# Splitting every tile of the experts' weights into hi and lo

**Profile.** One profiled execution on the slowest core, in us unless ns is written; L12 is line 12 of the kernel. 1 busy time (PEld: TensorE's weight loads), 2 busy tenths in 40 slices (PEclk: granted clock), 3 DMA queues, 4 the chain that ended last, 5 costly groups with the idle time before them and its releaser, 6 DMA issues.

```text
span 710.3 us, 8762 instructions
## 1 busy us (share of the span) xinstructions
PE 653.3 (92%) x3028; PEld 516.9 (73%) x3028; DVE 510.1 (72%) x578; ACT 427.1 (60%) x472; POOL 24.3 (3%) x14
## 2 busy tenths in 40 slices
PE   5999999999998999999979479999999999999993
PEld 4887888878776778888857467767776777677772
DVE  4544687554953548866544648998999899989995
ACT  6444637635752455355454529778877887788770
POOL 0100000400000000000000300000000000000000
PEclk9999999999998999999999769999999999999999
DMA  9945457636332346553186034999799979998941
GB/s 334 342 161 190 147 216 263 239 119 201 110 113 80 115 149 207 181 175 121 34 348 245 0 115 177 350 412 372 290 365 404 364 288 354 410 349 313 348 175 60
DMA packets 61053, 164.04 MB, mean 231 GB/s; under 512 B 4345, under 2 KB 9147, under 8 KB 52828
## 3 DMA queue, kind: packets, MB, share of 16 engines
q1 hardware_dynamic: 56432, 158.81, 61.5%
q10 hardware_dynamic: 4588, 4.80, 2.1%
HBM read 162.53 MB, written 2.64 MB: 233 GB/s over the span
## 4 chain that ended last, share of the span: by engine, by line
PE 65%; DVE 16%; issue 8%; ACT 5%; DVEq 3%; DMA 1%; POOL 0%; ACTq 0%; SPq 0%
PE ps L1439 14%; PE ps L1440 13%; PE ps L1447 13%; DVE w_lo L1219 8%; PE ps L1788 8%; PE ps L1420 4%; PE ps L1770 3%; PE ps L1818 3%; ACT w_hi L758 2%; DVEq L1365 2%; PE ps L1791 1%; PE ps L1582 1%; DVE y_lo L1342 1%; PE ps L1607 1%; DMA w_raw<-in_w_in 1%
## 5 line engine op out<-in xcount | busy, mean ns | idle before, releaser
L892 DVE TENSOR_TENSOR w_lo<-w_raw,w_hi 128x2048 fp32r<-128x2048 f32 (+2 forms) x54 | 118.4, 2211 | 56.3 <-ACT w_hi L498 55.7
L1439 PE MATMUL ps<-w_hi,act_hi 128*128 128x512 f32 (+1 forms) x304 | 120.3, 398 | 1.9 <-ACT w_hi L498 1.9
L1440 PE MATMUL ps<-w_hi,act_lo 128*128 128x512 f32 (+1 forms) x304 | 118.3, 391 | 0.0
L498 ACT ACTIVATE w_hi<-w_raw 128x2048 fp32r<-128x2048 f32 (+2 forms) x54 | 98.9, 1854 | 29.4 <-PE ps L1447 28.7
L1219 DVE TENSOR_TENSOR w_lo<-e_raw,w_hi 128x2048 fp32r<-128x2048 f32 (+2 forms) x48 | 97.4, 2063 | 9.2 <-ACT w_hi L758 9.2
L1219 DVE TENSOR_TENSOR w_lo<-w_raw,w_hi 128x2048 fp32r<-128x2048 f32 (+1 forms) x48 | 99.4, 2107 | 4.8 <-ACT w_hi L758 4.7
L758 ACT ACTIVATE w_hi<-w_raw 128x2048 fp32r<-128x2048 f32 (+1 forms) x48 | 84.3, 1767 | 1.1 <-PE ps L1791 1.0
L758 ACT ACTIVATE w_hi<-e_raw 128x2048 fp32r<-128x2048 f32 (+2 forms) x48 | 82.6, 1728 | 2.4 <-PE ps L1788 1.8
L1788 PE MATMUL ps<-w_hi,xg 128*128 128x512 f32 x236 | 75.0, 436 | 0.3 <-ACT xg L801 0.3
L1447 PE MATMUL ps<-w_lo,act_hi 128*128 128x512 f32 (+1 forms) x304 | 74.1, 386 | 0.0
L1439 PEld LDWEIGHTS ps<-w_hi,act_hi 128*128 128x128 f32 x304 | 58.5, 193 | 16.0 <-issue 4.1
(11 more groups left out here) (311 smaller groups left out, 969.3 us busy)
## 6 DMA issues: line engine op xcount, KB each, us to landing
w_raw<-in_w_in SPq DMA_DIRECT2D x32, 1024.0 KB, 5.4
w_raw<-in_w_expert_gate SPq DMA_DIRECT2D x24, 1024.0 KB, 6.9
e_raw<-in_w_expert_down SPq DMA_DIRECT2D x24, 1024.0 KB, 8.1
w_raw<-in_w_expert_up SPq DMA_DIRECT2D x16, 1024.0 KB, 6.7
e_raw<-in_w_expert_up SPq DMA_DIRECT2D x16, 1024.0 KB, 7.0
e_raw<-in_w_expert_gate SPq DMA_DIRECT2D x8, 1024.0 KB, 9.1
w_raw<-in_w_expert_down SPq DMA_DIRECT2D x8, 1024.0 KB, 7.8
w_raw<-in_w_xkv SPq DMA_DIRECT2D x4, 1024.0 KB, 5.7
```

What stands on the lines that cost most here:

```text
L498: A(bview(w_hi, b, blocks[b].shape), bview(w_raw, b, blocks[b].shape), ACT.Copy).then_inc(hi_done, 1)
L892: V.tensor_tensor(bview(w_lo, b, sh), bview(w_raw, b, sh), f32(bview(w_hi, b, sh)), ALU.subtract).then_inc(lo_done, 1)
L1439: MM(o, xh[:, t0 + k, i * P:(i + 1) * P], wh[:, k], start=first and k == 0, stop=False)
L1440: MM(o, xl[:, t0 + k, i * P:(i + 1) * P], wh[:, k], start=False, stop=False)
```

**Starting point.**

| | before |
|---|---|
| median of 3 runs, us | 708.67 (707.16 to 711.12) |
| profiled execution, us | 712.11 |
| its span, us | 710.3 |
| TensorE busy, us (share) | 653.3 (92%) |
| VectorE busy, us (share) | 510.1 (72%) |
| ScalarE busy, us (share) | 427.1 (60%) |
| DMA, mean GB/s over the span | 231 |

**Reference program.**

```python
logits = (h @ router_w) + router_b                 # 16 experts in 4 groups, top 2 of the best group
...
out = jnp.zeros_like(h)
for e in range(N_EXPERTS):                         # 16
    a = jax.nn.silu(h @ w_gate[e]) * (h @ w_up[e]) # (1024 x 512) each
    out = out + gates[..., e:e + 1] * (a @ w_down[e])  # 512 x 1024
```

**Patch.** The table of raw tiles becomes all zeros. Nine tiles of each group of four experts, 36 over the four groups, are then copied, subtracted and multiplied as the others are; the raw products and the load's wait on the products of those blocks are no longer issued.

```diff
-DIRECT = (0, 0, 0, 1, 1, 1, 2, 1, 1, 1, 1, 0)
+DIRECT = (0,) * 12
```

**Forecast.** The prediction took VectorE to bound the experts' stage: 19.2 us more subtraction less about 5 us filled in its waits gave 14 us slower, near 723 us. It predicted 722 us, range 715 to 728 us.

**Effect.** The edit cost 2.8% of the run time.

| | before | after |
|---|---|---|
| median, us | 709.67 (707.16 to 711.12, 4 runs) | 729.96 (727.58 to 733.77, 4 runs) |
| ratio to before | | 1.0282 (95% interval 1.0242 to 1.0322) |
| profiled execution, us | 712.11 | 727.58 |
| its span, us | 710.3 | 725.8 |
| VectorE busy, us | 510.1 | 529.1 |

The change costs 20.3 us. VectorE's busy time grows by 19.0 us, TensorE's hardly changes.

The account below looks back on a forecast made before the run.

Parts of the forecast that it names:

- The side: Whole kernel: slower by over 0.5%, given a chance of 0.90.
- the engine: Experts' stage, from about 440 us on: VectorE runs out first, busy 59.60 to 61.56 us of each 65 us stretch.
- the price of a tile: VectorE's lo subtraction: 512 more columns per tile, 2286 ns against 1752 ns, 0.534 us a tile, 19.2 us in all.
- ScalarE has room for the longer copies: Experts' stage: ScalarE has 13 to 19 us free in each 65 us stretch, so its longer copies fit.
- two split products cost TensorE no more than one plain one: Experts' products on TensorE: two split ones cost about 0.45 us against 592 ns recorded for a plain one.
- TensorE gains little or nothing: Experts' products: replacing 36 plain products by 72 split ones saves TensorE little or no time.
- they shrink when VectorE falls behind: VectorE's waits for the hi copy in the experts' stage, 6.1 us, get shorter, though not to nothing.
- about 5 us as filled: Experts' stage: about 5 us of VectorE's 16.9 us idle time takes up added subtraction work.
- About 14: Whole kernel: net slowdown of 14 us, from 19.2 us more subtraction less 5 us of filled waits.
- the forecast of 722 us: Whole kernel after the change: predicted 722 us, with a range of 715 to 728 us.
- The rival in which all 16.9 us of VectorE's idle time fill: Experts' stage: only 2.3 us of added subtraction appear, 711 us; chance 0.07 for within 0.5%.

**Why the prediction was wrong.**

**The main cause.** The kernel is slower because VectorE has 36 x 512 more columns to subtract in a stage whose pace it sets. With that longer subtraction alone, all other engines given the same work as before, the experts' stage grew by 20.70 us and the kernel took 735.18 us, more than the full change, which stays unexplained; with the whole change except that subtraction the kernel took 708.88 us against 709.92, ratio 1.0001 (0.9973 to 1.0028). The change itself: +20.65 us in the stage, +20.3 us in the medians.

**What was right.** The side, the engine, and the price of a tile: 2286 - 1752 = 534 ns, 19.2 us for 36 tiles. The Trainium skill, "VectorE: DVE Perf Modes", section "The TRN2 errata", gives (N + 151)/0.96 ns for a float32 `tensor_tensor` addition of N columns; by it an estimate for 512 more columns is 533 ns and for 2048 columns 2291 ns, and the subtractions of these traces agree with 2284 ns. Also right: ScalarE has room for the longer copies, and two split products cost TensorE no more than one plain one. Both were in the kernel that took 708.88 us.

**A reading that was off, without harm.** The prediction set 592 ns for a plain product against about 0.45 us for its two split ones, and concluded that TensorE gains little or nothing. The 36 plain products are 72 records in the trace before, two for each: 24 of `w_raw` with `xg`, and these:

```profile
L1791 PE MATMUL ps<-e_raw,a_st 128*128 128x512 f32 x24 | 11.6, 592 | 0.0
L1791 PE MATMUL ps<-e_raw,xg 128*128 128x512 f32 x16 | 8.2, 592 | 0.0
L1791 PE MATMUL ps<-w_raw,a_st 128*128 128x512 f32 x8 | 4.1, 592 | 0.0
```

On the chain before the change such a pair takes 0.86 us, and 14 split products take 3.25 us, 0.23 us each. By an estimate from these figures TensorE is spared about 0.4 us a tile, some 14 us in all. It bought no time: the kernel with the whole change except the longer subtraction has that gain too, and took what the kernel before took. TensorE does not set the pace here, however busy its records look.

**The step that failed.** The prediction said of VectorE's waits for the hi copy that "they shrink when VectorE falls behind", and took "about 5 us as filled". None were. Those waits are 6.1 us, six times, in the trace before, in the one after, and in those of the three experiments. With five of nine tiles changed the first three groups already grew by 2.65 to 2.71 us, the full price of five subtractions; with nine they grew by 4.67 to 4.79 us.

The traces show why: the wait is no slack beside VectorE's work but a link behind it. Once a group one of VectorE's subtractions releases TensorE's products; after them come the scatter and the gather of the next group's tokens, and only then can ScalarE evict and make the next hi copy, for which VectorE waits. If VectorE is 4.26 us later at the start of this run, the hi copy comes at least as much later: from the point where the chain leaves VectorE to that copy it took 17.42 us before and 17.95 us after, and VectorE then waited 1.23 and 1.25 us for it. So VectorE's idle time did not shrink at all: in the second group of experts it was busy 66.53 of 70.74 us before and 71.31 of 75.53 us after, idle 4.21 and 4.22 us. That this loop causes the constant wait is read from the chain; it was not tried by breaking the loop.

**The term that was missing.** The last group grew by 6.40 us, 1.6 us more than its nine subtractions. The last 16 products, which nothing follows that could hide them, ran partly at half clock. The chain before, then after (start us, length us, what):

```profile
695.44 3.99 PE ps L1788 x16
```

```profile
709.35 5.55 PE ps L1788 x16
```

and the windows around them, before and after (PE busy is the first figure behind the length; the granted clock stands before the DMA share):

```profile
694.00:698.00 4.00, 2.56 (x11) 2.12 (x12) 3.35 (x4) 0.00 (x0) 0.00 (x0) 1.00 0.00 0
```

```profile
708.00:712.00 4.00, 2.65 (x7) 2.08 (x8) 3.27 (x4) 0.00 (x0) 0.00 (x0) 0.68 0.00 0
712.00:716.00 4.00, 2.89 (x11) 1.98 (x9) 0.00 (x0) 1.08 (x2) 0.00 (x0) 0.89 0.00 0
```

5.55 - 3.99 = 1.56 us. This is one execution, and the fall does not follow from the longer subtraction every time: with that alone, the same 16 products took 4.00 us. Over the four runs of the changed kernel the time rises as the mean granted clock falls, from 727.58 us at 0.970 to 733.77 us at 0.963. The sum that fits the profiled execution is 19.2 us without anything filled, and about 1.5 us for the clock at the end: 20.7 us. "About 14" was too low by the 5 us that were taken off, and the forecast of 722 us with its bound of 728 us fell short of 729.96. The rival in which all 16.9 us of VectorE's idle time fill, 711 us, was further off still.

**What to carry to other kernels.**

Before counting an engine's waits as room for more work, follow the chain through them: a wait whose releaser was itself held back by this engine moves along with it and absorbs nothing. An engine that is busy 94% of a stage, as VectorE was here, can already set its pace, and then extra work there costs its whole duration from the first instruction on. The length of one round of a loop, read from an instruction that occurs once a round, tells this more surely than busy shares or spans of single executions: it held the price of five and of nine subtractions to within 0.15 us.

**What was not expected of the hardware.**

TensorE's granted clock fell in the experts' stage when VectorE had more to subtract. Before the change it stood at 1.00 in all four stretches of 65 us; after it, 0.97, with a fall to half (1.2 of 2.4 GHz) in each of the four groups and another in the last products. What the engine did before one of the falls, after the change (stretch and its length in us, then busy us of PE, PEld, DVE, ACT and POOL, the granted clock, DMA share, GB/s):

```profile
540.00:544.00 4.00, 2.06 (x9) 1.19 (x8) 3.69 (x8) 2.99 (x3) 0.00 (x0) 1.00 1.00 381
544.00:548.00 4.00, 3.05 (x9) 2.13 (x8) 4.00 (x3) 3.50 (x4) 0.00 (x0) 0.70 0.65 203
548.00:552.00 4.00, 4.00 (x17) 3.24 (x16) 4.00 (x2) 3.43 (x4) 0.00 (x0) 0.87 0.95 379
```

It was busy 2.06 of 4 us, waiting 1.94 us for VectorE's `a_st` (the activations), waited 0.95 us more for a lo part right after, and then ran at half clock for a while although work was there again. The Trainium skill, "TensorE: Matmul & The Clock Gate", section "Part 1: The HAM clock gate", says that the engine's own activity releases the throttle and that this gate has only two levels; the trace agrees, with windows of 2 us at 0.50 between others at 1.00.

Not every such pause ends in a fall. In the kernel with the whole change except the longer subtraction the clock stood at 1.00 through the stage, this stretch included:

```profile
534.00:536.00 2.00, 0.48 (x2) 0.45 (x3) 1.77 (x5) 2.00 (x2) 0.00 (x0) 1.00 1.03 430
```

With the longer subtraction alone, TensorE was busy 1.44 of 4 us in the third group (624 to 628 us) and the clock stood at 1.00 as well, while it fell in the first two groups. What decides between the two stays open.

What a fall costs depends on where it lands. Inside a group after the change it cost little that can be seen: group 3, with a fall, grew by 4.67 us, no more than its nine subtractions. The scatter behind the slowed products needs VectorE's `y_lo` in any case: with the same products at full clock (the kernel without the longer subtraction) the chain goes from the end of `y_lo` at 544.46 us to the scatter at 544.50 us. That a fall there only uses up time that TensorE would have waited is argued from this and was not tried. Where the fall hit plain products on the chain (the longer subtraction alone), two groups grew by 5.55 and 5.78 us where the third, without a fall, grew by 4.69. In the last products and the last scatter it cost 1.6 us after the change and 3.1 us with five of nine tiles changed.
